# The order of small work in an input projection: a table load, row splits, small transposes and power doublings moved

**Profile.** The page is one execution under the profiler, slowest core; times in us unless marked ns, Lnnn a source line. Parts: engine busy times, 40 slices in busy tenths (PEclk is TensorE's granted clock), DMA queues, the critical chain, the costliest instruction groups (busy, mean ns, idle before and its releaser), DMA issues.

```text
span 2367.6 us, 32523 instructions
## 1 busy us (share of the span) xinstructions
PE 2275.5 (96%) x12429; PEld 2101.4 (89%) x12429; DVE 1090.1 (46%) x2111; ACT 1005.1 (42%) x1655; POOL 1143.1 (48%) x603
## 2 busy tenths in 40 slices
PE   6999899788899999999999999999999999999998
PEld 5999887445799999999999999999899999999998
DVE  2888887676532534432534442524432345321212
ACT  4565442577343443433443442434342434343432
POOL 3546740054455455545454544454444444555554
PEclk9999999999899999999999999999999999999999
DMA  5544420141454343543343553333453333344443
GB/s 148 143 136 128 107 69 1 51 90 47 114 159 124 107 134 107 173 138 116 96 118 106 143 153 114 94 116 102 119 163 112 106 107 103 111 143 126 129 125 107
DMA packets 531118, 271.33 MB, mean 115 GB/s; under 512 B 95772, under 2 KB 524181, under 8 KB 530453
## 3 DMA queue, kind: packets, MB, share of 16 engines
q1 hardware_dynamic: 530965, 269.27, 39.5%
HBM read 251.86 MB, written 17.43 MB: 114 GB/s over the span
## 4 chain that ended last, share of the span: by engine, by line
PE 73%; DVE 1%; issue 0%; POOL 0%; ACT 0%; DVEq 0%; ACTq 0%; POOLq 0%
PE ffn_bank L138 24%; PE ffn_bank L139 24%; PE ffn_bank L140 24%; PE ffn_bank L2692 1%; PE ffn_bank L2603 1%; PE ffn_bank L2569 1%; DVE ffn_nv L2321 0%; POOL ffn_w_lo L2067 0%; PE ffn_bank L2615 0%; DVE ffn_xT L2412 0%; DVE ffn_mt L2331 0%; ACT ffn_w_hi L2077 0%; DVE ffn_bank L2433 0%; DVE ffn_xT L2406 0%; DVE ffn_yrow L2483 0%
## 5 line engine op out<-in xcount | busy, mean ns | idle before, releaser
L2067 POOL TENSOR_TENSOR ffn_w_lo<-ahead_w_raw,ffn_w_hi 128x1024 fp32r<-128x1024 f32 (+1 forms) x380 | 888.9, 2342 | 873.9 <-ACT ffn_w_hi L2077 873.7
L138 PE MATMUL ffn_bank<-ffn_xf_hi,ffn_w_hi 128*128 128x386 f32 (+5 forms) x1760 | 628.3, 357 | 9.8 <-DVE ffn_xf_lo L2464 5.7
L139 PE MATMUL ffn_bank<-ffn_xf_lo,ffn_w_hi 128*128 128x386 f32 (+5 forms) x1760 | 622.6, 354 | 0.0
L140 PE MATMUL ffn_bank<-ffn_xf_hi,ffn_w_lo 128*128 128x386 f32 (+5 forms) x1760 | 621.8, 353 | 0.0
L2077 ACT ACTIVATE ffn_w_hi<-ahead_w_raw 128x1024 fp32r<-128x1024 f32 (+1 forms) x380 | 391.6, 1033 | 510.3 <-PE ffn_bank L140 320.8
L138 PEld LDWEIGHTS ffn_bank<-ffn_xf_hi,ffn_w_hi 128*128 128x128 f32 x1760 | 332.1, 189 | 25.8 <-issue 11.7
L139 PEld LDWEIGHTS ffn_bank<-ffn_xf_lo,ffn_w_hi 128*128 128x128 f32 x1760 | 333.3, 189 | 12.9 <-issue 0.7
L140 PEld LDWEIGHTS ffn_bank<-ffn_xf_hi,ffn_w_lo 128*128 128x128 f32 x1760 | 332.9, 189 | 12.2
L138 PE MATMUL ffn_bank<-ffn_h_hi,ffn_w_hi 128*128 128x384 f32 (+2 forms) x880 | 312.3, 355 | 3.9 <-DVE ffn_xT L2412 3.6
L139 PE MATMUL ffn_bank<-ffn_h_lo,ffn_w_hi 128*128 128x384 f32 (+2 forms) x880 | 310.9, 353 | 0.0
L140 PE MATMUL ffn_bank<-ffn_h_hi,ffn_w_lo 128*128 128x384 f32 (+2 forms) x880 | 309.9, 352 | 0.0
(11 more groups left out here) (396 smaller groups left out, 3070.8 us busy)
## 6 DMA issues: line engine op xcount, KB each, us to landing
ahead_w_raw<-in_w_gate SPq DMA_DIRECT2D x220, 256.0 KB, 3.3
ahead_w_raw<-in_w_up SPq DMA_DIRECT2D x220, 256.0 KB, 3.2
ahead_w_raw<-in_w_down SPq DMA_DIRECT2D x160, 256.0 KB, 3.2
pin_w_raw<-in_w_in SPq DMA_DIRECT2D x120, 256.0 KB, 3.4
ahead_w_raw<-in_w_out SPq DMA_DIRECT2D x160, 128.0 KB, 2.7
ahead_w_raw<-in_w_down SPq DMA_DIRECT2D x80, 192.0 KB, 2.7
pin_xrow<-in_x_prompt SPq DMA_DIRECT2D x15, 512.0 KB, 6.1
out_y_prompt<-ffn_yrow SPq DMA_DIRECT2D x15, 512.0 KB, 4.6
```

The source lines that it names most:

```text
L138: pe.matmul(out, w_hi, x_hi, start=first, stop=False)
L139: pe.matmul(out, w_hi, x_lo, start=False, stop=False)
L140: return pe.matmul(out, w_lo, x_hi, start=False, stop=last)
L2067: pool.tensor_tensor(w_lo[n % 3][:, 0:c], w_raw[n % 2][:, 0:c], w_hi[n % 3][:, 0:c].bitcast(F32), ALU.subtract).then_inc(s_lo, 1)
```

**Timings so far.**

| what | before |
|---|---|
| time, median of 3 runs | 2371.43 us (2367.58 to 2371.45) |
| the profiled execution's own time | 2369.35 us |
| its span | 2367.6 us |
| PE busy | 2275.5 us (96%) |
| PEld busy | 2101.4 us (89%) |
| DVE busy | 1090.1 us (46%) |
| ACT busy | 1005.1 us (42%) |
| POOL busy | 1143.1 us (48%) |
| mean TensorE clock granted | 0.987 |

**Computes.**

```python
z = rmsnorm(x, p['norm_mix']) @ p['w_in']              # 1024 -> 1536 columns
za, zg, zq, zk, zv, zc = jnp.split(z, SPLITS, axis=-1)
a = za * jax.nn.sigmoid(zg)
a, conv_new = causal_dwconv(a, conv_past, p['conv_a_w'], p['conv_a_b'])   # 31 taps
...
a_bar = jnp.exp(lam * step)                            # S5: complex diagonal
b_bar = ((a_bar - 1.0) / lam)[:, :, None] * b_mat
```

**Change tried.** On ScalarE a root of four elements of the identity is computed before the first rows are squared; its output is overwritten by the true root later. The first block's row splits now stand ahead of the cast of the third weight. The small transposes (convolution taps, past rows, S5 parameters) and their copies move behind the first product. On VectorE the doubling of the powers moves from before the last block's gating to behind its taps.

```diff
+            act.wait_ge(s_zero, 2)
+            act.activation(root[:], ident[:, 0:4], ACT.Sqrt)
             for t in range(RT[0]):
                 rows_squared(0, t)
...
-            for n in range(3):
+            def small_in():
+                act.wait_ge(s_tapt, 1)
...
+            for n in range(2):
                 hi(n)
                 x_split(0, n)
-            for k in range(3, KD):
+            for k in range(2, KD):
                 x_split(0, k)
-            act.wait_ge(s_tapt, 1)
...
+            hi(2)
             for b in range(NB):
                 more = b + 1 < NB
                 for j in range(MZ):
...
                     hi(b * MZ + j + 3)
+                    if (b, j) == (0, 0):
+                        small_in()
...
                 if FBLK[b][2]:
                     for i in range(TAPS_ALL):
                         conv_sample(i)
+            ssm_powers(dve, s5_chain, H)
             dve.wait_ge(s_ct, 4)
...
             for k in range(KD):
                 turn(0, k)
-            pe.wait_ge(s_taps, 16 * (3 + SMALL_LOADS))
-            for t in range(2):
-                cols = slice(t * P, (t + 1) * P)
-                pe.transpose(acc_b[0][:, t * CONV_W:(t + 1) * CONV_W], tap_rows[:, cols], ident[0:CONV_W, 0:CONV_W])
...
             for b in range(NB):
                 more = b + 1 < NB
                 for j in range(MZ):
                     product(b, j)
+                    if (b, j) == (0, 0):
+                        pe.wait_ge(s_taps, 16 * (3 + SMALL_LOADS))
...
     cmul(dve, chain, V["bb_re"], V["bb_im"], wide(V["c0r"]), wide(V["c0i"]), I["b_re"][:], I["b_im"][:],
          V["u0"], V["u1"], V["u2"], V["u3"])
+
+
+def ssm_powers(dve, chain, H):
+
+    pw = [H["pw_re"], H["pw_im"]]
     n = 1
     while n < L:
```

More of the change, by code:

```diff
@@ L326, in _ @@
                 rows_scaled(0, t)
-            for n in range(3):
+            def small_in():
+                act.wait_ge(s_tapt, 1)
+                for t in range(2):
+                    act.activation(cw[:, t * CONV_W:(t + 1) * CONV_W], acc_b[0][:, t * CONV_W:(t + 1) * CONV_W], ACT.Copy)
+                    ins = act.activation(av[:, t, PAD + SEQ:PAD + SEQ + PAD], acc_b[0][:, 2 * CONV_W + t * PAD:2 * CONV_W + (t + 1) * PAD], ACT.Copy)
+                ins.then_inc(s_tap_in, 1)
+                act.wait_ge(s_tapt, 2)
+                act.activation(s5_inputs["small"][:], acc_b[1][:, 0:5 * PAIRS], ACT.Copy).then_inc(s_tap_in, 1)
+            for n in range(2):
                 hi(n)
                 x_split(0, n)
-            for k in range(3, KD):
+            for k in range(2, KD):
                 x_split(0, k)
-            act.wait_ge(s_tapt, 1)
-            for t in range(2):
[L334 to L338, removed]
+            hi(2)
             for b in range(NB):
@@ L513, in _ @@
                     product(b, j)
+                    if (b, j) == (0, 0):
+                        pe.wait_ge(s_taps, 16 * (3 + SMALL_LOADS))
+                        for t in range(2):
+                            cols = slice(t * P, (t + 1) * P)
+                            pe.transpose(acc_b[0][:, t * CONV_W:(t + 1) * CONV_W], tap_rows[:, cols], ident[0:CONV_W, 0:CONV_W])
+                            ins = pe.transpose(acc_b[0][:, 2 * CONV_W + t * PAD:2 * CONV_W + (t + 1) * PAD], past_rows[:, cols], ident[0:PAD, 0:PAD])
+                        ins.then_inc(s_tapt, 1)
+                        pe.wait_ge(s_taps, 16 * (3 + SMALL_LOADS))
+                        pe.wait_ge(s_small_wide, 1)
+                        pe.transpose(acc_b[1][:, 0:5 * PAIRS], s5_inputs["rows"][:], ident[0:5 * PAIRS, 0:5 * PAIRS]).then_inc(s_tapt, 1)
                     if more and j == MZ - 2:
@@ L704, in ssm_tables @@
     V = {n: t[:] for n, t in H.items()}
-    pw = [H["pw_re"], H["pw_im"]]
     def wide(v):
```

**After the run.** Run time went down by 0.72%.

The changed kernel took 2353.55 us, median of 4 runs (2350.16 to 2354.36), against 2370.85 us for 4 runs of the kernel before: 17.3 us less, a ratio of 0.9928 with a 95% interval of 0.9916 to 0.9940. The profiled execution took 2350.16 us, the shortest of the four, with a span of 2348.4 us, 19.2 us under the span before.

The account below looks back on a forecast made before the run. The prediction took TensorE to bound the projection, its 60 products running almost without a gap. Start and end of the projection were to give 8 + 7 = 15 us from a base near 2371: 2356.0 us, range 2350.0 to 2363.0.

Parts of the forecast that it names:

- the head: Stretch up to the projection's first product on TensorE: starting that product sooner was to gain about 8 us.
- the tail: Last block's gating, taps and power doublings, to the end of the projection stage: it was to end some 7 us sooner.
- A first product at about 20 us: On TensorE, with table loaded early and splits ahead of the third cast: first product at about 20 instead of 29.30 us.
- About 8 us are left: Start of the projection: about 9 us come off, some 1.3 us of small transposes go behind the first product, leaving about 8.
- TensorE ends some 10 us sooner: Last block: with the powers' delay of the gating removed, TensorE ends some 10 us sooner than its last eviction at 330.03.
- With GpSimd done I count about 2.5 us: Power doublings on VectorE behind the last taps: about 2.5 us instead of 13.4 us, once GpSimd is done.
- some 7 us: End of the projection stage, with the powers behind VectorE's taps: a gain of some 7 us.
- the forecast's own 7 for the taps: VectorE's taps in the last block were to end only some 7 us sooner, with the powers then behind them.
- The way to a slower end: First product still waits, powers keep 13.4 us behind the taps, stage ends 3 us later: 2374 us; slower by over 0.2%: 0.02.

**Why the prediction was right.**

The forecast was 2356 us, within 2350 to 2363, as 8 us from the head and 7 from the tail. 2353.55 us was measured, 17.3 us under the kernel before. The main cause of the gain is that TensorE, which bounds the projection, starts its first product 9.6 us sooner and at full clock, and no longer stands for 6.9 us in the last block, while the powers, now run after GpSimd's work, add only 2.3 us at the end. The stage behind the projection begins at 312.46 us instead of 330.83. Of these 18.4 us the head gave 10.1 (ScalarE copied the last block's first product out of PSUM at 263.83 us instead of 273.92) and the tail the other 8.3. From that point to the end the two traces agree within 0.9 us. Both terms were too small, so the forecast owes nothing to errors that cancelled.

- "A first product at about 20 us": it started at 19.72, before at 29.30. The order of the cast made most of it. With the third weight's cast alone put back ahead of the row splits the first product started at 25.56, since ScalarE stood 4.27 us for that weight's load, and the kernel took 2360.54 us, 7.0 more than with the whole change. The other 3.7 us are the table load (rows were scaled from 11.39 us instead of 13.28) and the small transposes with their wait for VectorE (1.83 us ahead of the first product before, from 27.47 to 29.30). These two are read from the traces; no run took them apart.

- "About 8 us are left" was mis-sized: 10.1 us were measured at the last block's first product and 10.5 at the start of the next stage with the powers left in their old place (320.37 us against 330.83). The sum took the first product as slow as before, and charged 1.3 us for the small transposes behind it. What failed is that a wait of TensorE also costs clock. Before, it did nothing for 5.2 us, its granted clock fell from 2.4 to 1.2 GHz, and the first product began at half clock and took 5.99 us. After, its longest gap there was 0.5 us, the clock stayed at 2.4 GHz, the product took 4.35 us, and the transposes 0.54. That it was the clock was shown by filling the wait: with the cast put back, the product took 6.11 us; with 48 transposes whose results nobody reads in the same wait, 4.34, in one execution.

- "TensorE ends some 10 us sooner" in the tail was right: its last product was copied out 20.0 us sooner, 9.9 of them beyond the head. Here the half clock behind the 6.9 us wait had been counted, from the product that ended 3 us late. With the powers put back ahead of the last block's gating, both the wait of 6.9 us and a clock of 0.50 behind it returned, the next stage began at 320.37, and the kernel took 2359.17 us.

- "With GpSimd done I count about 2.5 us" for the powers was right: 2.3 us. It was also needed. With the powers behind the gating but ahead of the taps, TensorE was just as free, yet the powers took 14.3 us while GpSimd worked, the next stage began at 324.40, and the kernel took 2363.83 us, 10.3 more than with the whole change. That is 4.7 us more, too, than with the powers left ahead of the gating: with the powers that long, freeing TensorE alone lost time, because VectorE then ended the stage. The "some 7 us" of the tail were 8.3 in the trace. VectorE's taps ended at 326.38 us before and at 309.66 after, 6.6 us sooner beyond the head, and the forecast's own 7 for the taps and 2.5 for the powers, put behind 326.38, would end the stage near 322, some 8 us sooner. So its 7 was rounded low. With the tail alone, on the old head, the next stage began 7.9 us sooner and the time fell by 7.0 us (4.0 to 9.5).

- The way to a slower end, in which the head gives nothing and long powers end the stage 3 us later, did not come about: the first product found its weights ready and the clock at 2.4 GHz at 19.72, and the powers did not keep their 13.4 us. Its price for long powers was near the mark, though: in the test with the powers ahead of the taps they ended the stage 4.0 us later than where they stood first.

The long instructions of the powers end when a GpSimd instruction ends: before, at 282.02 beside 281.99 us and 290.35 beside 290.31; with the powers ahead of the taps, at 280.09 beside 280.07, 286.15 beside 286.11 and 288.71 beside 288.66. The Trainium skill, on the page SBUF — State Buffer, section Who interferes with whom, says that a VectorE instruction with two inputs in SBUF contends with a GpSimd instruction that reads SBUF, that the ports they share are an exclusive lock, and that issue order decides which of the two blocks. By that rule an instruction of 0.17 us that comes late takes as long as GpSimd's remainder, up to 2.4 us, and the traces agree.

**What to carry to other kernels.**

Look in an in-order engine's program for work whose data lands late and that stands ahead of work which the bounding engine needs: moving one cast of 1.06 us behind six short splits was worth 7 us here. Price a wait of TensorE together with the clock behind it: here the waits of 5.0 to 6.9 us were followed by half clock and made the next product 1.6 to 2.8 us longer. So read the granted clock of the stretch before taking an old duration over into a sum. Put chains of tiny VectorE instructions where GpSimd is idle, and not only off the critical path: the same 18 instructions took 2.3 us there and 13 to 14 us elsewhere.

**What the runs showed of the hardware.**

- In the 5.2 us without work TensorE's clock fell, and it ran at 1.2 GHz until 33 us, through its last transposes and the first part of the first product. A gap of 2.45 us between the last product and the next stage after the change left the clock at 1.00.
- Transposes whose results nobody reads kept the clock at 2.4 GHz through a wait of some 5 us, in one execution, and delayed the first product by 0.26 us.
- A table load cost its 1.28 us and no more: before, it began at 11.54, 0.01 us after the last square's sum was read, and the root followed the load's end at 12.82 within 0.01 us. The Trainium skill, on the page ScalarE: Activation LUTs, section What ACT_TABLE_LOAD costs, adds a drain of about 1.38 us to each switch; no such gap shows here, and the measurement decides. A root of four elements, placed where ScalarE had no data yet, moved the whole load under the rows' landing, and the squares then needed no load of their own.
